# Nine norms between matrix products, each cut into two halves of the tokens

## The chip, the cores and the metric

The kernel runs on one core of a Trainium2 chip. The metric is the device time of one execution in microseconds (us); the time before is the median of three runs. A core has five engines that work beside each other, each through its own instructions in order: TensorE (PE in the profile; its weight loads stand as PEld), VectorE (DVE), ScalarE (ACT), GpSimd (POOL) and SyncE (SP, which here only issues DMAs). They wait for one another through semaphores. SBUF is the memory beside the engines, PSUM the eight banks into which TensorE writes.

## The reference

Two stacks of two layers each on 512 tokens of width 1024, all in float32. A layer of the first stack (a0, a1) is a norm, a projection, two kinds of attention, gates, an output product, a second norm and a feed-forward part. The second stack (b0, b1) adds 256 context tokens (b1 needs them only as keys), scales and shifts its norms by a modulation, and norms each branch again before it is added to x. Cut to the norms and what stands on either side:

```python
def rms_norm(x, g):
    return x * rsqrt(mean(x * x, axis=-1) + EPS) * g

for l in range(2):                                   # a0, a1
    h = rms_norm(x, norm1[l]);  proj = h @ w_in[l]   # then attention and gates
    x = x + merged @ w_o[l]
    h2 = rms_norm(x, norm2[l]); up = h2 @ w_up[l]    # then convolution, gelu
    x = x + hidden @ w_down[l]
x = rms_norm(x, norm_f)                              # joined by ctx for the second stack
for l in range(2):                                   # b0, b1
    h = rms_norm(x, g0) * (1 + scale) + shift;  p = h @ w_in_2[l]
    x = x + rms_norm(y @ w_out_2[l], g1) * gate
    h = rms_norm(x, g2) * (1 + scale2) + shift2; u = h @ w_ffn_in_2[l]
    x = x + rms_norm(hidden @ w_ffn_out_2[l], g3) * gate2
```

## The kernel before

**Layout.** Activations lie turned: 128 of the 1024 features on the partitions, the tokens along the free axis, so x is eight chunks of 128 x 512 (128 x 768 with the context: LAT is tokens 0 to 511, CTXS 512 to 767). A weight matrix comes in slabs of 1024 x 256, 1 MB each. Every product is made of three matmuls in a reduced float32 format: high part by high part, high by low, low by high (`products`, L551 to L555). So both operands are split into a high part (a copy by ScalarE) and the rest (a subtraction).

**Slabs.** For each slab there is a step `Prepare`. SyncE loads it into one of two raw buffers (L468), ScalarE copies the high part (L481) and GpSimd makes the rest (L494, the subtraction is L504) into one of two pairs of split buffers. A split buffer is free again when TensorE has done the last product of the slab before the last; a raw buffer when GpSimd has split its content. `project` (L522) goes through the slabs: a slab is two chunks of output, a chunk is two pieces (`Half`) of four k steps, and each piece handles all tokens. `Prepare` of the next slab stands at the head of a slab. One list of steps is written out for the whole kernel (`order_of_work`), and each engine takes its part of it in the order of that list; a step that waits holds up all that stands behind it on its engine.

**A norm.** Each output chunk of the product in front is taken out of PSUM. ScalarE squares it, VectorE adds the squares over the eight chunks (L680), TensorE sums over the partitions by a product with ones (`Root`, L690), ScalarE takes Ln and Exp for the root (L694). Then for each chunk: a scaling on VectorE (L729 in the first stack, L1839 in the second), the high part on ScalarE, the rest on VectorE (L745, L1858). In the second stack a branch is normed first (L1880 scales it, L1889 on VectorE and L1898 on GpSimd add the chunks to x in turn) and the sum is normed after that. `square_root`, `norm_plain`, `norm_into`, `adaln` and `add_normed` write these steps as one block behind the product in front and ahead of the next one.

**The nine places.** In order of time: 1 norm1 of a0, after x is turned in; 2 norm2 of a0, behind w_o; 3 norm1 of a1, behind down; 4 norm2 of a1, behind w_o; 5 norm_f, the context turned in, the first norm of b0, behind down; 6 branch norm and second norm of b0, behind w_out; 7 branch norm of b0 and first norm of b1, behind ff_out; 8 branch norm and second norm of b1, behind w_out; 9 branch norm of b1 and the output, behind ff_out. At places 5 and 7 SyncE also loads the Fourier matrices (`LoadDft`, L1919, 2.7 MB), after a mark `begins` that all engines have to pass; the product after the norm is `ft`, then come two short Fourier products, then a load of the rotary tables (`LoadRope`, L2104) and the projections `dq` and `dk`, each followed by a rotation (L2118).

Of the kernel before, what the change touches and what calls it, by code (L numbers as in the profile page):

```python
# [15 lines left out]
P = 128  # L16
# [224 lines left out]


# [200 lines left out]
def take_slab(k, name):  # L443
# [3 lines left out]
    slab.n, slab.name, slab.src = n, name, k.sources[name].pop(0)  # L447
# [64 lines left out]
Half = namedtuple("Half", "job a b")  # L512
# [4 lines left out]
def out_of(k, job):  # L517

    return [(k.bank[u.bank][:, 0:t1 - t0], t0, t1, u) for (t0, t1), u in zip(job.spans, job.uses)]


def project(k, name, n_slabs, x, spans, evacuate, chunk0=0, parts=None, reads=1):  # L522
    chunk, piece = chunk0, []
    for s in range(n_slabs):
        slab, steps = take_slab(k, name)
        piece += steps
        for j in range(slab.nf // P):
            for a, b in parts or [(0, slab.nk)]:
                uses = [k.banks.take(reads) for _ in spans]
                job = Job(slab, slice(j * P, (j + 1) * P), a, b, spans, uses, x)  # L530
                yield piece + [Half(job, a, (a + b) // 2)]
                yield [Half(job, (a + b) // 2, b)]
# [18 lines left out]

def products(nc, out, w_hi, w_lo, x_hi, x_lo, first, last):
# [5 lines left out]
def tensor_half(k, pe, st):  # L558
    job = st.job
    if st.a == job.kk0:  # L560
        pe.wait_ge(k.on["weights_hi"].sem, k.on["weights_hi"].at(job.slab.n))
        pe.wait_ge(k.on["weights_lo"].sem, k.on["weights_lo"].at(job.slab.n))
        for u in job.uses:
            wait_drained(k, pe, u)
    for kk in range(st.a, st.b):
        for sem, value in reached(k, job.x.ready[kk]):
            pe.wait_ge(sem, value)
        for out, t0, t1, u in out_of(k, job):
            done = products(k.nc, out, job.slab.hi[:, kk, job.cols], job.slab.lo[:, kk, job.cols],
                            job.x.hi[:, kk, t0:t1], job.x.lo[:, kk, t0:t1], kk == job.kk0, kk == job.kk1 - 1)  # L570
            if kk == job.kk1 - 1:
                done.then_inc(k.full[u.bank].sem, k.full[u.bank].mark(pe, u.full))


def tensor_tokens(k, pe, st):
# [4 lines left out]
    for kk in range(job.kk1):  # L580
        for sem, value in reached(k, job.x.ready[kk]):
# [38 lines left out]
Square = namedtuple("Square", "norm c")  # L620
Root = namedtuple("Root", "norm uses")
# [5 lines left out]
class Norm:  # L627
# [3 lines left out]
    def __init__(self, name, x, ready, spans, temps, rstd, before):  # L631
        self.name, self.x, self.ready, self.spans = name, x, ready, spans
        self.temps, self.rstd, self.before = temps, rstd, before
        self.t0, self.t1 = spans[0][0], spans[-1][1]


def square_root(k, nm):

    steps = [Square(nm, c) for c in range(DC)]
    uses = [k.banks.take() for _ in nm.spans]  # L640
    for u in uses:
        k.banks.give(u)
    return steps + [Root(nm, uses)]


def ahead(n, first, second):
    for c in range(n + 1):
        if c < n:
            yield first(c)
        if c:  # L650
            yield second(c - 1)


def scalar_square(k, act, st):
    nm, c = st.norm, st.c
    n = nm.t1 - nm.t0
    for sem, value in reached(k, nm.ready[c]):
        act.wait_ge(sem, value)
    if c == 0:
        for sem, value in reached(k, nm.before):  # L660
            act.wait_ge(sem, value)
    if c > 2:
        act.wait_ge(k.on["norm_sum"].sem, k.on["norm_sum"].at((nm.name, c - 2)))
    t = nm.temps[0 if c == 0 else 1 + (c - 1) % 2]
    act.activation(t[:, 0:n], nm.x[c][:, nm.t0:nm.t1], ACT.Square).then_inc(
        k.on["norm_square"].sem, k.on["norm_square"].mark(act, (nm.name, c)))


def vector_square(k, dve, st):
    nm, c = st.norm, st.c  # L670
    n = nm.t1 - nm.t0
    if c == 0:
        return
    if c == 1:
        dve.wait_ge(k.on["norm_square"].sem, k.on["norm_square"].at((nm.name, 0)))
    else:
        dve.wait_ge(k.on["norm_sum"].sem, k.on["norm_sum"].at((nm.name, c - 1)))
    dve.wait_ge(k.on["norm_square"].sem, k.on["norm_square"].at((nm.name, c)))
    total, t = nm.temps[0], nm.temps[1 + (c - 1) % 2]
    k.nc.vector.tensor_tensor(total[:, 0:n], total[:, 0:n], t[:, 0:n], ALU.add).then_inc(  # L680
        k.on["norm_sum"].sem, k.on["norm_sum"].mark(dve, (nm.name, c)))


def tensor_root(k, pe, st):
    nm = st.norm
    pe.wait_ge(k.on["norm_sum"].sem, k.on["norm_sum"].at((nm.name, DC - 1)))
    pe.wait_ge(k.loads["masks_in"].sem, k.masks_loaded)
    for (a, b), u in zip(nm.spans, st.uses):
        wait_drained(k, pe, u)
        k.nc.tensor.matmul(k.bank[u.bank][:, 0:b - a], k.ones[:], nm.temps[0][:, a - nm.t0:b - nm.t0],  # L690
                           start=True, stop=True).then_inc(k.full[u.bank].sem, k.full[u.bank].mark(pe, u.full))


def scalar_root(k, act, st):  # L694
    nm = st.norm
    act.wait_ge(k.on["const_zero"].sem, k.on["const_zero"].at("eps"))
    for (a, b), u in zip(nm.spans, st.uses):
        act.wait_ge(k.full[u.bank].sem, u.full)
        act.activation(nm.rstd[:, a:b], k.bank[u.bank][:, 0:b - a], ACT.Ln, scale=1.0 / D, bias=k.eps[:]).then_inc(
            k.drained[u.bank].sem, k.drained[u.bank].mark(act, u.empty))  # L700
        act.wait_ge(k.drained[u.bank].sem, u.empty)
        act.activation(nm.rstd[:, a:b], nm.rstd[:, a:b], ACT.Exp, scale=-0.5).then_inc(
            k.on["norm_root"].sem, k.on["norm_root"].mark(act, (nm.name, a)))


def root_of(k, nm):
    return [(k.on["norm_root"], (nm.name, a)) for a, _ in nm.spans]


def norm_plain(k, name, x, ready, gain, hi, lo, rstd, temps, before):  # L710

    nm = Norm(name, [x[:, c, :] for c in range(DC)], ready, SPAN1, temps, rstd, before)
# [2492 lines left out]
```

## Time and profile before

| | us |
|---|---|
| median of three runs (4521.09 to 4533.52) | 4524.9 |
| the profiled execution | 4516.29 |
| its span, first to last instruction | 4515.0 |

| engine | busy us | share of the span |
|---|---|---|
| TensorE matmuls | 3876.7 | 86% |
| TensorE weight loads | 3140.9 | 70% |
| VectorE | 1572.9 | 35% |
| ScalarE | 1385.7 | 31% |
| GpSimd | 1283.9 | 28% |

The mean granted TensorE clock is 0.902 of 2.4 GHz. Shares are means over stages of different limits: what a norm costs is seen in the stretch around it, where one looks at which engine waits and for what.

### The profile page before, as it was taken

What the parts mean: (1) busy time and instruction counts of PE and PEld (TensorE: products, weight loads), DVE (VectorE), ACT (ScalarE), POOL (GpSimd) and SP (SyncE); (2) the same over time, 40 slices, a digit from 0 to 9 for tenths busy, and PEclk for the clock granted to TensorE, in tenths of its full rate; (3) what the DMA queues carried; (4) which work ended last, traced back from release to release, by engine and by line L of the source; (5) the groups of instructions that cost most, each with busy time, mean ns of one, the idle gap of its engine ahead of it and who ended that gap; (6) DMA issues with size and microseconds to landing.
All of it is one profiled execution on the core that took longest, in us unless ns stands there. A gap on an engine that the chain in (4) does not pass through costs nothing. (4 is left out here: it accounts for less than half of the span.)

```text
span 4515.0 us, 48040 instructions
## 1 busy us (share of the span) xinstructions
PE 3876.7 (86%) x19884; PEld 3140.9 (70%) x19884; DVE 1572.9 (35%) x2513; ACT 1385.7 (31%) x2000; POOL 1283.9 (28%) x496
## 2 busy tenths in 40 slices
PE   7988799989888999787877776999968778877997
PEld 5866688868666888565766665888855567765886
DVE  3322433233224232333555534111133345443113
ACT  3344323233433232333323223221122433323222
POOL 3303344433033443110222222222321013223443
PEclk9998899999988999886789887999988778878998
DMA  3122232221322222100111320111211010111231
GB/s 104 64 88 84 72 103 93 84 84 56 99 75 80 93 93 93 67 24 5 47 61 52 112 81 33 56 59 60 65 55 51 15 33 29 33 34 56 91 102 63
DMA packets 309660, 299.09 MB, mean 66 GB/s; under 512 B 5770, under 2 KB 306884, under 8 KB 308932
## 3 DMA queue, kind: packets, MB, share of 16 engines
q1 hardware_dynamic: 307392, 295.06, 20.2%
q8 instruction: 159, 2.61, 0.3%
q10 hardware_dynamic: 2052, 0.95, 0.1%
q14 instruction: 57, 0.47, 0.0%
HBM read 293.90 MB, written 2.10 MB: 66 GB/s over the span
## 5 line engine op out<-in xcount | busy, mean ns | idle before, releaser
L504 POOL TENSOR_TENSOR w_lo<-w_raw,w_hi 128x2048 fp32r<-128x2048 f32 (+3 forms) x260 | 1022.1, 3931 | 2771.4 <-ACT w_hi L185 2403.4
L553 PE MATMUL banks<-b_h,w_hi 128*128 128x512 f32 (+1 forms) x1664 | 624.3, 375 | 37.9 <-DVE b_h L1858 27.2
L554 PE MATMUL banks<-b_h,w_hi 128*128 128x512 f32 (+1 forms) x1664 | 605.2, 364 | 0.0
L555 PE MATMUL banks<-b_h,w_lo 128*128 128x512 f32 (+1 forms) x1664 | 603.9, 363 | 0.0
L185 ACT ACTIVATE w_hi<-w_raw 128x2048 fp32r<-128x2048 f32 (+3 forms) x260 | 427.2, 1643 | 533.8 <-PE banks L555 467.9
L553 PE MATMUL banks<-a_h,w_hi 128*128 128x512 f32 x1216 | 498.7, 410 | 58.0 <-issue 25.3
L555 PE MATMUL banks<-a_h,w_lo 128*128 128x512 f32 x1216 | 492.8, 405 | 0.0
L554 PE MATMUL banks<-a_h,w_hi 128*128 128x512 f32 x1216 | 489.3, 402 | 0.0
L553 PEld LDWEIGHTS banks<-b_h,w_hi 128*128 128x128 f32 x1664 | 326.0, 196 | 108.5 <-issue 43.5
L555 PEld LDWEIGHTS banks<-b_h,w_lo 128*128 128x128 f32 x1664 | 326.4, 196 | 54.1
L554 PEld LDWEIGHTS banks<-b_h,w_hi 128*128 128x128 f32 x1664 | 326.5, 196 | 52.3 <-issue 3.0
L553 PEld LDWEIGHTS banks<-a_h,w_hi 128*128 128x128 f32 x1216 | 234.6, 193 | 142.7 <-issue 75.7
L554 PEld LDWEIGHTS banks<-a_h,w_hi 128*128 128x128 f32 x1216 | 235.4, 194 | 54.6
L555 PEld LDWEIGHTS banks<-a_h,w_lo 128*128 128x128 f32 x1216 | 234.3, 193 | 55.9
L185 ACT ACTIVATE b_u<-b_u 128x768 f32<-128x768 f32 (+1 forms) x140 | 102.5, 732 | 415.5 <-DVE b_u L2673 389.0
L2702 PE MATMUL banks<-b_u 128*128 128x128 f32 x1120 | 170.7, 307 | 46.6 <-issue 34.6
L2702 PEld LDWEIGHTS banks<-b_u 128*128 128x128 f32 x1120 | 155.6, 217 | 56.1 <-issue 54.0
L553 PE MATMUL banks<-b_hidden,w_hi 128*128 128x512 f32 (+1 forms) x528 | 189.7, 359 | 0.0
L555 PE MATMUL banks<-b_hidden,w_lo 128*128 128x512 f32 (+1 forms) x528 | 188.5, 357 | 0.0
L554 PE MATMUL banks<-b_hidden,w_hi 128*128 128x512 f32 (+1 forms) x528 | 188.0, 356 | 0.0
L553 PE MATMUL banks<-w_hi,b_h 128*128 128x128 f32 (+1 forms) x480 | 148.6, 310 | 0.5 <-issue 0.5
L554 PE MATMUL banks<-w_lo,b_h 128*128 128x128 f32 (+1 forms) x480 | 146.4, 305 | 0.0
(308 smaller groups left out, 6513.5 us busy)
## 6 DMA issues: line engine op xcount, KB each, us to landing
w_raw<-w_in SPq DMA_DIRECT2D x48, 1024.0 KB, 5.2
w_raw<-w_mod SPq DMA_DIRECT2D x48, 1024.0 KB, 5.2
w_raw<-w_up SPq DMA_DIRECT2D x44, 1024.0 KB, 5.1
w_raw<-w_ffn_in SPq DMA_DIRECT2D x40, 1024.0 KB, 5.1
w_raw<-w_in SPq DMA_DIRECT2D x40, 512.0 KB, 3.7
w_raw<-w_down SPq DMA_DIRECT2D x16, 1024.0 KB, 5.0
w_raw<-w_ffn_out SPq DMA_DIRECT2D x16, 768.0 KB, 4.3
w_raw<-w_ffn_out SPq DMA_DIRECT2D x16, 640.0 KB, 4.0
```

Source lines behind the costliest of these rows:

```text
L185: return self.engine.activation(out, in_, func, **kw)
L504: pool.engine.tensor_tensor(k.wlo[slab.split % 2][:, flat], k.raw[slab.n % 2][:, flat], k.whi[slab.split % 2][:, flat].bitcast(F32), ALU.s ...
L553: nc.tensor.matmul(out, w_hi, x_hi, start=first, stop=False)
L554: nc.tensor.matmul(out, w_hi, x_lo, start=False, stop=False)
L555: return nc.tensor.matmul(out, w_lo, x_hi, start=False, stop=last)
L2702: done = k.nc.tensor.matmul(k.bank[use.bank][:, (i - i0) * P:(i - i0 + 1) * P], st.x[:, i * P:(i + 1) * P], st.x[:, i * P:(i + 1) * P], st ...
```

## The change

The product in front of a norm is made in two passes over the tokens (`TwoPasses`): tokens 0 to 255, then 256 to 511 (LAT, then CTXS, where the context still counts). The first pass goes through slabs 0 to 3, the second through slabs 2 and 3, which still lie split, and then 0 and 1, which are loaded and split again. Squares are emitted one chunk behind the product (`Chain.squared`). The other steps of the first half's norm are a list of pieces, dealt out by `beside` at a rate (pieces of norm per piece of product) from the third piece of the second pass on; those of the second half are dealt out beside the first half of the next two slabs (`Group`), which are gone through once for each part of the tokens, with PSUM banks kept. Norms have one token part each, and names by it; an operand of products (`written`) is waited for by token part.

Also: the context is turned in during the feed-forward part of a1; `dq` is projected together with `ft` ahead of the Fourier products, its rotation stays behind `LoadRope`; the output of the second half of tokens is stored last; the feed-forward parts of the second stack go 5, 5, 6, 6 chunks; temporaries lie elsewhere; the set-up of the second stack stands after the first two slabs of a0.

```diff
+class TwoPasses:
+    def pieces(self, n, chain):
+        k, span, piece = self.k, self.passes[n], []
+        if n == 0:
+            self.slabs = []
+            todo = [(s, None) for s in range(4)]
+        else:
+            todo = [(2, self.slabs[2]), (3, self.slabs[3]), (0, None), (1, None)]
+        for s, slab in todo:
+            if slab is None:
+                slab, steps = take_slab(k, self.name, self.slabs[s].src if n else None)
+                piece += steps if n or s < 3 else []
+                self.slabs.append(slab)
+            elif s == 3:
+                piece.append(Prepare(slab.n + 1))
+            for j in range(slab.nf // P):
+                chunk, use = 2 * s + j, k.banks.take()
+                job = Job(slab, slice(j * P, (j + 1) * P), 0, slab.nk, [span], [use], self.x)
+                first, second = halves_of(job)
+                yield piece + first
+                yield second
+                slab.done = use
+                piece = self.evacuate(chunk, n, job) + chain.squared(chunk)
+                k.banks.give(use)
+        yield piece + chain.squared(None)
...
+class Group:
...
+    def pieces(self, t0, t1):
+        k, piece = self.k, []
+        for i, (slab, steps, chunks) in enumerate(self.jobs):
+            if t0 == 0 and i == 0 or t1 >= self.spans[-1][1] and i == 1:
+                piece += steps
...
+def beside(pieces, chain, first, rate):
+    owed = 0.0
+    for i, piece in enumerate(pieces):
+        yield piece
+        owed += rate if i >= first else 0.0
+        while owed >= 1:
+            owed -= 1
+            yield next(chain, [])
+
+def cross(k, ending, chains, group, passes, marks=(), rates=(1.5, 1.5), others=()):
+    yield from ending.pieces(0, chains[0])
+    yield from beside(ending.pieces(1, chains[1]), chains[0], 2, rates[0])
+    yield from chains[0]
+    yield [Mark(name) for name in marks]
+    yield from group_after(k, chains[1], group, passes, rates[1], others)
+
+def group_after(k, chain, group, passes, rate, others=()):
+    group.begin()
+    yield from beside(group.pieces(*passes[0]), chain, 1, rate)
+    yield from chain
+    for span, other in zip(passes[1:], list(others) + [iter(())] * len(passes)):
+        yield from beside(group.pieces(*span), other, 1, rate)
+        yield from other
...
+def added_and_normed(k, tag, l, which, x, y, y_ready, rstd, temps, then, span, before):
...
+    def rest():
+        yield nm.root(k)
+        yield from ahead(DC, *stages, lambda c: nx.square(c))
+        yield from follows            # nx.root, then scaled, high part and rest of each chunk
...
+PASSES = [(0, S // 2), (S // 2, S)]
-FF_PARTS2 = [(0, 6), (6, 6), (12, 5), (17, 5)]
+FF_PARTS2 = [(0, 5), (5, 5), (10, 6), (16, 6)]
... (first_layer)
-    yield from project(k, "w_o", 4, Operand(m.merged[:, 0], m.merged[:, 1], merged_ready), SPAN1, add_to(k, x, added))
-    yield norm2
+    ending = TwoPasses(k, "w_o", ..., PASSES, add_by_pass(k, x, added))
+    group = Group(k, hx, SPAN1, [("up_a", 0, up_a), ("up_v", 0, up_v)])
+    yield from cross(k, ending, [chain for chain, _ in norm2], group, PASSES, [tag + "mixed"])
... (second_layer)
+    passes = spans if sides == 2 else PASSES
+    group = Group(k, hx, spans, [("ft", 0, keep), ("dq", 0, keep_queries)])
+    for i, piece in enumerate(cross(k, ending, chains[0:2], group, normed if sides == 2 else [LAT], [tag + "begins"],
+                                    (1.5, 1.5) if l == 0 else (0.9, 0.7), chains[2:])):
+        yield piece
+        if Mark(tag + "begins") in piece:
+            yield load
+    group = Group(k, hx, spans, [("ff_g", 0, ff_g), ("ff_u", 0, ff_u)])
+    yield from cross(k, ending, [chain for chain, _ in made], group, passes, (), (0.8, 0.7) if sides == 2 else (1.5, 1.5))
+    yield from ending.pieces(0, made[0][0])
+    yield from beside(ending.pieces(1, made[1][0]), chained(made[0][0], outs[0]), 2, 1.3)
+    yield from chained(made[0][0], outs[0])
+    yield from chained(made[1][0], outs[1])
```

## Rows read from the trace of the kernel before

**Rows 1.** The page's busy times; then TensorE's waits: us in total, times, longest.
```profile
PE 3876.7 (86%) x19884; PEld 3140.9 (70%) x19884; DVE 1572.9 (35%) x2513; ACT 1385.7 (31%) x2000; POOL 1283.9 (28%) x496
...
PE banks L690 <- DVE b_n L680: 119.9, 8, 29.8
```

**Rows 2.** Windows over places 1, 2, 5 to 9: length, busy (instructions) by engine, granted clock.
```profile
24.05:47.70 23.65, 10.41 (x28) 5.70 (x27) 16.21 (x26) 14.28 (x23) 0.87 (x1) 0.71 0.17 56
536.50:558.60 22.10, 10.62 (x27) 6.01 (x27) 15.82 (x24) 12.25 (x17) 0.00 (x0) 0.69 0.00 2
...
1820.65:1869.80 49.15, 19.65 (x71) 14.01 (x71) 35.87 (x59) 26.24 (x42) 0.61 (x1) 0.69 0.27 99
2732.85:2795.00 62.15, 18.74 (x56) 12.37 (x55) 47.52 (x67) 28.26 (x42) 10.84 (x5) 0.59 0.00 1
3346.55:3409.70 63.15, 17.84 (x33) 9.08 (x32) 47.87 (x68) 26.92 (x39) 10.42 (x5) 0.53 0.17 61
4075.75:4118.60 42.85, 13.42 (x30) 6.71 (x30) 31.96 (x43) 18.04 (x26) 6.58 (x4) 0.60 0.00 1
4482.70:4515.00 32.30, 9.05 (x35) 6.75 (x34) 19.02 (x24) 8.14 (x12) 6.56 (x4) 0.62 0.16 65
```

**Rows 3.** TensorE's timeline at place 5, products flowing: start, us, operation, shape.
```profile
1869.53 0.28 PE L553 MATMUL banks<-b_h,w_hi 128*128 128x256 f32 x1
...
1869.89 0.40 PE L553 MATMUL banks<-b_h,w_hi 128*128 128x512 f32 x1
...
1870.58 0.28 PE L553 MATMUL banks<-b_h,w_hi 128*128 128x256 f32 x1
```

**Rows 4.** TensorE's timeline at places 2 and 8: the roots.
```profile
542.58 2.08 PE L690 MATMUL banks<-a_t,ones_c 128*128 128x512 f32 x2 [5.93 <-DVE a_t L680]
...
4081.83 2.07 PE L690 MATMUL banks<-b_n,ones_c 128*128 128x512 f32 x2 [5.93 <-DVE b_n L680]
4103.05 2.08 PE L690 MATMUL banks<-b_n,ones_c 128*128 128x512 f32 x2 [19.15 <-DVE b_n L680]
```

**Rows 5.** ScalarE's timeline at place 2.
```profile
544.68 1.28 ACT L181 ACT_TABLE_LOAD   x1 [2.95 <-PE banks L690]
```

**Rows 6.** Groups by shape, the two steps of a slab's split: busy, mean ns.
```profile
L504 POOL TENSOR_TENSOR w_lo<-w_raw,w_hi 128x2048 fp32r<-128x2048 f32 x164 | 755.7, 4608 | 1687.2 <-ACT w_hi L185 1460.9 <-issue 226.3
...
L185 ACT ACTIVATE w_hi<-w_raw 128x2048 fp32r<-128x2048 f32 x164 | 312.8, 1907 | 382.5 <-PE banks L555 333.5 <-DMA w_raw<-w_in 45.5 <-DMA w_raw<-w_out 3.3
```

**Rows 7.** Groups by shape, VectorE's steps with both inputs in SBUF: busy, mean ns.
```profile
L1487 DVE TENSOR_TENSOR a_hidden<-a_cv,a_hidden 128x512 fp32r<-128x512 f32 x44 | 79.6, 1809 | 33.8 <-ACT a_hidden L185 33.8
...
L745 DVE TENSOR_TENSOR a_h<-a_t,a_h 128x512 fp32r<-128x512 f32 x32 | 21.9, 685 | 0.5
...
L1839 DVE SCALAR_TENSOR_TENSOR b_n<-x,gain,b_rstd 128x256 f32<-128x256 f32 x24 | 11.5, 478 | 0.0
```

**Rows 8.** Timelines of VectorE and GpSimd in one stretch of a0's feed-forward part.
```profile
571.65 3.07 DVE L1487 TENSOR_TENSOR a_hidden<-a_cv,a_hidden 128x512 fp32r<-128x512 f32 x1 [0.77 <-ACT a_hidden L185]
...
569.54 4.61 POOL L504 TENSOR_TENSOR w_lo<-w_raw,w_hi 128x2048 fp32r<-128x2048 f32 x1 [5.83 <-ACT w_hi L185]
```

**Rows 9.** DMA issues, with KB of each and median us to landing; then SyncE's timeline.
```profile
w_raw<-w_in SPq DMA_DIRECT2D x48, 1024.0 KB, 5.2
...
b_dftl<-c_dftl SPq DMA_DIRECT2D x2, 2048.0 KB, 7.8
...
1838.68 0.43 SPq L1924 DMA_DIRECT2D b_dftl<-c_dftl  x1
...
1839.63 0.43 SPq L478 DMA_DIRECT2D w_raw<-w_in  x1
```

**Rows 10.** A short wait at TensorE and the granted clock behind it: timeline, then window.
```profile
490.14 0.77 PE L553 MATMUL banks<-a_merged,w_hi 128*128 128x512 f32 x1 [3.67 <-issue]
...
490.00:493.00 3.00, 2.86 (x7) 2.34 (x8) 2.24 (x4) 0.63 (x1) 0.04 (x1) 0.50 0.58 180
```

**Rows 11.** TensorE's timeline at the rotation of b1's queries.
```profile
3447.47 2.07 PE L2118 MATMUL banks<-b_dq,b_rot 128*128 128x512 f32 x2 [5.67 <-ACT b_dq L185]
```

More of the change, by code:

```diff
@@ L646, in ahead, with square, root @@
[L646 to L651, printed above, removed]
+        self.t0, self.t1 = span
+        self.tokens, self.side, self.squares, self.latest = slice(*span), int(span[0] >= S), 0, None
+    def square(self, c):
+        self.squares += 1
+        return [Square(self, self.squares - 1, c)]
+    def root(self, k):
+        use = k.banks.take()
+        k.banks.give(use)
+        return [Root(self, use)]
@@ L706, in root_of @@
[L706 to L712, printed above, removed]
+    act.wait_ge(k.full[use.bank].sem, use.full)
+    act.activation(nm.rstd[:, nm.tokens], k.bank[use.bank][:, 0:nm.t1 - nm.t0], ACT.Ln, scale=1.0 / D,
+                   bias=k.eps[:]).then_inc(k.drained[use.bank].sem, k.drained[use.bank].mark(act, use.empty))
@@ L713, in norm_plain, with halves_ready @@
+    act.wait_ge(k.drained[use.bank].sem, use.empty)
+    act.activation(nm.rstd[:, nm.tokens], nm.rstd[:, nm.tokens], ACT.Exp, scale=-0.5).then_inc(
+        on.sem, on.mark(act, nm.name))
+def halves_ready(k, name):
+    return [[(k.on["h_hi"], (name, c)), (k.on["h_lo"], (name, c))] for c in range(DC)]
+def norm_plain(k, name, x, ready, gain, hi, lo, rstd, temps, span, before):
+    nm = Norm(name, x, ready, span, temps, rstd, before)
     nm.gain, nm.hi, nm.lo = gain, hi, lo
-    steps = square_root(k, nm) + list(ahead(DC, lambda c: Scaled(nm, c), lambda c: Rest(nm, c)))
@@ L715, in norm_plain @@
[L715 removed]
+    def rest():
+        yield nm.root(k)
+        yield from ahead(DC, lambda c: [Scaled(nm, c)], lambda c: [Rest(nm, c)])
+    return Chain(nm, rest()), halves_ready(k, name)
 def vector_scaled(k, dve, st):
@@ new lines, in second_layer, with chained, normed_into, rest @@
+    yield from chained(made[1][0], outs[1])
+def chained(first, second):
+    yield from first
+    yield from second
+def normed_into(k, l, x, x_ready, h, rstd, temps, span, before):
+    nm = Norm(f"norm_f_{span[0]}", x, x_ready, span, temps, rstd, before)
+    nm.gain = lambda c: k.vec("norm_f", c)
+    ready = [[(k.on["x_dve"], (nm.name, c))] for c in range(DC)]
+    nx, follows, h_ready = adaln(k, l, 0, f"b{l}_ada0_{span[0]}", x, ready, h[:, 0], h[:, 1], rstd, temps, span, before)
+    def rest():
+        yield nm.root(k)
+        yield from ahead(DC, lambda c: [NormedX(nm, c)], lambda c: nx.square(c))
+        yield from follows
+    return Chain(nm, rest()), h_ready
```

527 lines of the change are left out of this document (296 added, 231 removed).

## The prediction

> **What bounds the kernel now.** I read the page's engine shares first: TensorE is busy 86% of the span, ScalarE and VectorE about a third, so a change pays by what it takes out of TensorE's waits [rows 1]. Those waits have 119.9 us on roots of the second stack's norms alone [rows 1]: TensorE is waiting for VectorE's sum of squares. Then I cut a window over each of the nine places, from the end of the last product in front to the end of the first chunk behind [rows 2], and took off the products' own time. The reader is to see that VectorE works through these windows while TensorE is busy for a third to a half of them, at a clock of 0.53 to 0.71. A 512-column product issues every 0.23 us and a 256-column one every 0.12 [rows 3], so a chunk is 24 x 0.23 = 5.6 us, or 8.4 with the context. What is lost: place 1, 23.7 - 5.6 = 18; places 2, 3 and 4, 22.1 - 5.6 = 16.5 each (2 shown, 3 and 4 within 0.1 of it); place 5, 49.2 - 8.4 - 1.9 for the context's sixteen transposes (0.12 each at most, as a 256-column product) = 39; place 6, 62.2 - 8.4 = 54; place 7, 63.2 - 5.6 = 57.5; place 8, 42.9 - 5.6 = 37; place 9, the tail, 32. Together 287 us, 6.4% of the span. That is the prize; no part of it needs to stay if the halves cover each other.
>
> **What two passes cost by themselves.** Products: about 1,580 of 512 columns become twice as many of 256. Two of 0.12 for one of 0.23 is 0.00 to 0.01 us each, so 0 to 16 us; taken 8, as the row's last digit can't tell. Slabs: 16 are loaded and split again. Nothing waits for bandwidth, but the split is 1.91 us on ScalarE and then 4.61 on GpSimd [rows 6], 6.5 together after the buffer is free, while a half pass over the other buffer's slab lasts only 48 x 0.12 = 5.7. So each fresh slab in a half pass keeps TensorE waiting some 0.9 us even if both engines start at once; five such slabs at a place of two 256-token passes.
>
> **Who is in the way of whom.** First, VectorE beside GpSimd. A subtraction of 512 columns takes 0.69 us alone, but 1.81 in the mean where it meets a split [rows 7]: it starts at 571.65, 2.1 us into a split, and ends 0.56 after it [rows 8]. So a VectorE step with both inputs in SBUF stands still until the split ends. Every step of a norm but the taking out of PSUM is of this kind. Before, no split ran during a norm; after, one runs for 4.6 of each 6.6 us wherever fresh slabs follow one another. The Trainium skill (SBUF — State Buffer, Who interferes with whom) calls the pair's port an exclusive lock that goes to whoever starts first, GpSimd's loss as well as VectorE's; the row shows VectorE's loss only. By the page each of the 16 new splits would start up to 0.7 us later, 11 us more in the sum; I don't add it.
>
> Second, the order of the list. In the second pass the first norm pieces stand ahead of the split of slab 0, on ScalarE, and the last ones ahead of that of slab 1. **Place 2 by steps**, from the start of the second pass: root after the third piece, 4.3; it takes 1 us, the table load 1.28 [rows 5], Ln and Exp 0.9, so the first scaling is at 7.3. Two scaled chunks later ScalarE copies slab 0's high part, 8.7 to 10.6, though slab 2 was done at 6.3. GpSimd splits to 15.3; TensorE ran out at 12.0: 3.3 lost. VectorE, blocked from 10.7 to 15.3, finishes the eight chunks at about 20.5; only then slab 1's copy, 20 to 21.9, and split, to 26.6; TensorE ran out at 21.0: 5.6 lost. Then 1.4 at the second slab of the next product, two half roots 1.2, first pass 1.0: 12.6. A wait of 3.7 us is followed by 0.50 of the clock, the 1.2 GHz level, for some 3 us [rows 10], so three such waits cost 4.5 more: 17. If the copies and splits came in at once, it would be five waits of 0.9 and the roots: 5.
>
> So I price each place between two ends: **covered** (splits and norm steps fit into one another) and **in line** (each waits for the other).
>
> - Places 2 to 4: lost 5 or 17, gain 11.5 or -0.5 each. I take 3 each, near the end that I can follow step by step: 9.
> - Place 1 has nothing in front to run beside; a half root comes some 3 us earlier, the second half's squares then hold TensorE 2.5 us: 0 to 2, taken 1.
> - Place 6: the chain of 512 tokens from first root to end of the first chunk is 36.8 us at place 8 (4081.8 to 4118.6) [rows 2, 4]. It starts 5.7 into a pass of 22.6, and 5.6 are the chunk's own: 14 us stay uncovered, with the context's end and roots 19. In line, three splits (13.8) and their waits come on top: 39. Gain 35 or 15; taken 23.
> - Place 7: the same chain beside a pass of only 17 (three-quarter slabs): 18.5. Then the Fourier matrices. Their load now stands between the mark and the raw load of the next product's second slab. 2 MB land 7.8 us after issue; the raw slab went out 0.95 later and is 1 MB, 5.2 alone [rows 9]: 12 us after the mark by the sum of the two less that shift, then 6.5 for the split. TensorE has one chunk, 5.6, to do meanwhile: 13 lost. ScalarE stands in that same queue waiting for the raw slab, so the context's chain starts late: 5. 36.5, or 53 with splits in line. Gain 21 or 5; taken 10.
> - Place 5: two norms in a row inside one pass of 17. The second root stands on TensorE behind the tenth piece and holds the second pass: 3 to 12. The Fourier load again, with only 256 columns to do: 13 to 15; second half and context late by 12; rest 1 to 6: 29 to 46. Gain 10 or -7; taken -2.
> - Place 8: four roots in TensorE's own queue, each stopping products until VectorE is there: 22 to 40; gain 15 or -3, taken 3.
> - Place 9: half a chain instead of one behind the last product, less 3 to 8 of waits in the second pass: 9 or 4; taken 6.
> - Rotations: a wait of 5.7 at b1 [rows 11] and one of 2 at b0 go, as the queries are made earlier; but TensorE now meets the rotation directly behind the mark, with the tables' load (some 3 to 5 us) uncovered in either layer. -2 to -8, taken -5.
>
> Sum: 9 + 1 + 23 + 10 - 2 + 3 + 6 - 5 - 8 = **37 us**. The profiled execution, 4516.3, would be 4479; the median lies 8.6 above it, so 4524.9 - 37 = **4488**. Bounds: all covered 34.5 + 2 + 35 + 21 + 10 + 15 + 9 - 2 - 0 = 124.5, so 4400; all in line -1.5 + 0 + 15 + 5 - 7 - 3 + 4 - 8 - 16 = -11.5, so 4536.
>
> **Rivals.** *Covered.* ScalarE and VectorE are idle two thirds of the time [rows 1], and a norm step beside a split may find the gaps: 4400, with 4385 to 4455 as its room. Against it stand [rows 8], and that ScalarE's copies are queued behind norm steps. *Waits change their name.* TensorE's wait for sums of squares becomes one for roots and splits of equal size; the second pass is just stretched by the norm it was to hide: 4525, within 0.3%. Places 5 and 8 look like this already. *Slower: the reloaded slabs.* Place: ScalarE's queue in the second pass, where slab 0's and slab 1's copies stand behind norm steps that stand behind the split before. Price: two waits at each of eight places; in line they are 3.3 and 5.6 at place 2. Where they are no longer than that, the sum stays at the in-line end; it decides from there on. With 1.8 us more per wait (0.8 of wait, 1 at half clock), sixteen of them are 29 us on top: 4565, with 4538 to 4595 as its room. For it: at place 8 a GpSimd addition of the norm stands in the same queue as the split.
>
> **Chances.** The forecast (4455 to 4511) 0.43, covered 0.22, changed names (4511 to 4538) 0.15, slower 0.20. About 0.3% (13.6 us) is what a measurement of this kernel can tell from no change. All of the covered case and the forecast are faster: 0.65; same 0.15; slower 0.20. The range reaches from the covered sum into the slower case, 4400 to 4550.
>
> **What would show it.** Right: TensorE's waits of roots for L680 in the second stack fall from 119.9 us to under 60; a new group of waits of 2 to 8 us at products of slab 0 and 1 in second passes, released by GpSimd's split; VectorE's norm steps with means of 1 us and more where alone one of 256 columns takes 0.48 [rows 7]; a wait of some 13 us for the split at the second slab behind `begins`, twice; places 6 and 7 with most of the gain. Wrong: splits ready before TensorE asks (then it is the covered case), or half-column products at more than 0.12 us, or second passes that stretch beyond 35 us.

## The result: 25 us slower, and the profile after

The changed kernel takes 4549.7 us (median of four runs, 4548.4 to 4557.9) beside 4524.9 for the kernel before, a ratio of 1.0052 with a 95% interval of 1.0038 to 1.0066. The forecast was 4488, faster; the change has the other sign. That the time lies in the stated range of 4400 to 4550, by 0.3 us, is luck: the range reached so far for a rival whose condition did not hold.

The profiled execution after is 4547.1 us long, 32.1 more than that before [rows 1]. Its page, its clock, and the waits of TensorE (line waited at, what for: us in total, times, longest; the last row is from the kernel before, where L553 is the same line):

```profile
span 4547.1 us, 52041 instructions
PE 3905.4 (86%) x21486; PEld 3250.2 (71%) x21486; DVE 1725.2 (38%) x2791; ACT 1442.5 (32%) x2198; POOL 1349.4 (30%) x528
```

```profile
core 0: 4547.1 us, clock 0.909
```

```profile
PE banks L667 <- issue: 132.6, 44, 16.1
PE banks L818 <- DVE b_n L809: 53.0, 9, 12.9
PE banks L667 <- POOL w_lo L507: 9.8, 5, 2.8
PE banks L2286 <- DMA b_rot<-c_rot: 10.6, 2, 5.3
...
PE banks L553 <- issue: 38.3, 12, 8.0
```

The waits for roots of the second stack fell from 119.9 us to 53.0, as forecast. In their place stand waits at the first product of a slab: "L667 <- issue" has 132.6 us, where the same line had 38.3 before; some of both belong to other stages. The waits for the rotation matrix have 10.6. Adding up every gap over 0.3 us on TensorE gives 614.6 us before and 613.9 after: the waits changed their place and kept their sum. The products at full rate are 9.6 us dearer (1,602 of 512 columns at 0.232 became twice as many of 256 at 0.119). What is left is products that take longer than that: for each of 256 or 512 columns after which the next starts more than 1.3 times that interval later, with no wait between them, I add up the excess, and call it that of slow products. The sum is 288 us before and 316 after, and of it 155 and 179 lie in stretches with a granted clock of 0.50, the 1.2 GHz level; so 24 of the 28 more are products at half clock. Together -1 for waits, +10 for products and +28 for slow products make up, within 5 us, the 32. The mean granted clock rose all the same, from 0.902 to 0.909, a point for the last section.

By stage, as time in TensorE's timeline between the first products of two operations that both kernels have; the change reorders the last stack's feed-forward parts (5, 5, 6, 6 for 6, 6, 5, 5), so at the border between places 6 and 7 one output chunk (8.5 us), and between 8 and 9 one (5.6 us), is counted back:

| stage, from its first product | before | after | gain | gain forecast |
|---|---|---|---|---|
| start to the first branch product, layer 0 (place 1) | 450.4 | 452.4 | -2.0 | 1 |
| to the first down product (place 2) | 192.4 | 201.8 | -9.4 | 3 |
| third down to branch, layer 1 (place 3) | 459.1 | 460.0 | -0.9 | 3 |
| to the first down product (place 4) | 192.4 | 205.1 | -12.7 | 3 |
| first to third down, layer 1 | 246.4 | 248.1 | -1.7 | 0 |
| third down to the last value product (place 5, rotation) | 174.0 | 194.5 | -20.5 | -4.5 |
| to the first output projection, layer 0 | 701.6 | 700.9 | 0.7 | 0 |
| to the fourth feed-forward output (place 6) | 641.4 | 621.8 | 19.6 | 23 |
| to the last value product (place 7, rotation) | 190.9 | 193.0 | -2.1 | 7.5 |
| to the first output projection, layer 1 | 534.1 | 537.2 | -3.1 | 0 |
| to the fourth feed-forward output (place 8) | 425.6 | 427.0 | -1.4 | 3 |
| to the end (place 9) | 60.3 | 58.8 | 1.5 | 6 |

(First to third down of layer 0, 246.4 in both, is left out. The forecast's -5 for rotations is put half to place 5, half to place 7; its -8 for products has no stage of its own. The stage between places 7 and 8 is not touched by any edit and still lies between 530.6 and 546.2 in the profiled executions below, so a few us there mean nothing.) Place 6 did what was hoped; places 2, 4 and 5 lost 43 us together. By the two sums above, taken stage by stage, place 2 has 6.7 us more of waits and 1.5 more of slow products, place 4 7.2 and 4.2, place 5 9.1 and 9.5.

**Place 2, where to look.** First TensorE's timeline (start, us, operation, the wait before it and what ended it), then ScalarE's, GpSimd's and VectorE's:

```profile
503.88 0.36 PE L667 MATMUL banks<-a_merged,w_hi 128*128 128x256 f32 x1 [2.19 <-ACT w_hi L185]
539.42 0.55 PE L667 MATMUL banks<-a_merged,w_hi 128*128 128x256 f32 x1 [3.29 <-issue]
550.48 0.36 PE L667 MATMUL banks<-a_merged,w_hi 128*128 128x256 f32 x1 [2.40 <-ACT w_hi L185]
563.99 0.36 PE L667 MATMUL banks<-a_h,w_hi 128*128 128x256 f32 x1 [1.34 <-issue]
585.35 0.47 PE L667 MATMUL banks<-a_h,w_hi 128*128 128x512 f32 x1 [3.85 <-issue]
...
532.76 1.90 ACT L185 ACTIVATE w_hi<-w_raw 128x2048 fp32r<-128x2048 f32 x1
540.03 0.42 ACT L185 ACTIVATE a_h<-a_t 128x256 fp32r<-128x256 f32 x1 [4.76 <-DVE a_t L858]
543.81 1.90 ACT L185 ACTIVATE w_hi<-w_raw 128x2048 fp32r<-128x2048 f32 x1
578.72 1.90 ACT L185 ACTIVATE w_hi<-w_raw 128x2048 fp32r<-128x2048 f32 x1
...
534.80 4.53 POOL L507 TENSOR_TENSOR w_lo<-w_raw,w_hi 128x2048 fp32r<-128x2048 f32 x1 [16.71 <-ACT w_hi L185]
545.83 9.29 POOL L507 TENSOR_TENSOR w_lo<-w_raw,w_hi 128x2048 fp32r<-128x2048 f32 x2 [6.51 <-ACT w_hi L185]
580.75 4.50 POOL L507 TENSOR_TENSOR w_lo<-w_raw,w_hi 128x2048 fp32r<-128x2048 f32 x1 [16.86 <-ACT w_hi L185]
...
535.00 4.60 DVE L874 TENSOR_TENSOR a_h<-a_t,a_h 128x256 fp32r<-128x256 f32 x1 [0.93 <-ACT a_h L185]
546.11 4.55 DVE L809 TENSOR_TENSOR a_t<-a_t,a_t 128x256 f32<-128x256 f32 x1 [0.77 <-ACT a_t L185]
550.59 0.41 DVE L1572 TENSOR_TENSOR x<-x,banks 128x256 f32<-128x256 f32 x1
550.92 4.49 DVE L809 TENSOR_TENSOR a_t<-a_t,a_t 128x256 f32<-128x256 f32 x1
```

The first wait of the second pass, 3.29 at 539.42, is slab 0: copied by ScalarE at 532.76, split by GpSimd from 534.80 to 539.3. Beside that split VectorE's subtraction of 256 columns lasts 4.60 (0.43 where no split runs), so ScalarE has no norm step until 540.03 (its row says 4.76 of waiting), and slab 1's copy, behind the steps that follow, begins at 543.81: the second wait, 2.40 at 550.48. Two more sums of squares then stand through slab 1's and the next slab's split, 4.55 and 4.49. VectorE's addition out of PSUM (550.59) takes its usual 0.41 inside the second of two splits that follow one another (545.83, 4.6 each). The last wait, 3.85 at 585.35, is one that the prediction doesn't have: the slab behind the group. Both weight buffers are held by the group through both of its passes, and when the first comes free, ScalarE's copy stands behind the evacuations of the group's first slab (578.72).

**Place 5, the load in front.** SyncE's queue (start, us, transfer), then ScalarE, VectorE and TensorE:

```profile
1874.77 0.34 SPq L2082 DMA_DIRECT2D b_dft<-c_dft  x1
1875.15 0.43 SPq L2083 DMA_DIRECT2D b_dftl<-c_dftl  x1
1876.10 4.66 SPq L481 DMA_DIRECT2D w_raw<-w_in  x2
...
1887.80 1.91 ACT L185 ACTIVATE w_hi<-w_raw 128x2048 fp32r<-128x2048 f32 x1 [13.63 <-DMA w_raw<-w_in]
1890.56 4.07 DVE L886 SCALAR_TENSOR_TENSOR x<-x,vectors,b_rstd 128x256 f32<-128x256 f32 x1 [15.86 <-ACT b_rstd L185]
1894.44 0.55 PE L667 MATMUL banks<-b_h,w_hi 128*128 128x256 f32 x1 [16.11 <-issue]
```

SyncE stands at the Fourier load until the mark at 1874.8 is reached, and the raw slab goes out behind its three transfers, at 1876.1; the kernel before has the same order [rows 9], with a norm in front that covered it. It has landed at 1887.8; ScalarE has waited 13.63 for it, and with ScalarE the second half's norm (VectorE idle 15.86). TensorE waits 16.11. At place 7 the same wait is 12.07.

### The profile page after: what moved, and what is told of

The parts are those of the page before. It is cut to its first block and busy times, and to the rows that moved or that the text cites. A ratio compares the mean times of both kernels' runs of the same rounds, so it can differ in the third digit from the quotient of the medians.

```text
span 4547.1 us, 52041 instructions
## 1 busy us (share of the span) xinstructions
PE 3905.4 (86%) x21486; PEld 3250.2 (71%) x21486; DVE 1725.2 (38%) x2791; ACT 1442.5 (32%) x2198; POOL 1349.4 (30%) x528
## 5 line engine op out<-in xcount | busy, mean ns | idle before, releaser
L507 POOL TENSOR_TENSOR w_lo<-w_raw,w_hi 128x2048 fp32r<-128x2048 f32 (+3 forms) x276 | 1086.7, 3938 | 2749.4 <-ACT w_hi L185 2392.2
L667 PE MATMUL banks<-b_h,w_hi 128*128 128x512 f32 (+1 forms) x1728 | 637.8, 369 | 72.9 <-issue 38.9
L668 PE MATMUL banks<-b_h,w_hi 128*128 128x512 f32 (+1 forms) x1728 | 618.1, 358 | 0.0
L185 ACT ACTIVATE w_hi<-w_raw 128x2048 fp32r<-128x2048 f32 (+3 forms) x276 | 453.9, 1645 | 434.4 <-PE banks L669 338.3
L667 PE MATMUL banks<-a_h,w_hi 128*128 128x512 f32 (+1 forms) x1344 | 521.7, 388 | 48.0 <-issue 35.7
L669 PE MATMUL banks<-a_h,w_lo 128*128 128x512 f32 (+1 forms) x1344 | 512.3, 381 | 0.0
L668 PE MATMUL banks<-a_h,w_hi 128*128 128x512 f32 (+1 forms) x1344 | 510.0, 379 | 0.0
L667 PEld LDWEIGHTS banks<-b_h,w_hi 128*128 128x128 f32 x1728 | 341.2, 197 | 143.9 <-issue 84.8
L668 PEld LDWEIGHTS banks<-b_h,w_hi 128*128 128x128 f32 x1728 | 341.5, 198 | 49.2 <-issue 2.5
L667 PEld LDWEIGHTS banks<-a_h,w_hi 128*128 128x128 f32 x1344 | 259.1, 193 | 114.1 <-issue 63.3
L669 PEld LDWEIGHTS banks<-a_h,w_lo 128*128 128x128 f32 x1344 | 258.6, 192 | 51.5
L668 PEld LDWEIGHTS banks<-a_h,w_hi 128*128 128x128 f32 x1344 | 259.3, 193 | 48.8
L667 PE MATMUL banks<-b_hidden,w_hi 128*128 128x512 f32 (+1 forms) x576 | 200.9, 349 | 9.7 <-issue 9.1
L667 PE MATMUL banks<-a_hidden,w_hi 128*128 128x512 f32 (+1 forms) x448 | 159.5, 356 | 17.1 <-issue 16.0
L669 PE MATMUL banks<-a_hidden,w_lo 128*128 128x512 f32 (+1 forms) x448 | 158.1, 353 | 0.0
```

Source lines behind the costliest of these rows:

```text
L185: return self.engine.activation(out, in_, func, **kw)
L507: pool.engine.tensor_tensor(k.wlo[slab.split % 2][:, flat], k.raw[slab.n % 2][:, flat], k.whi[slab.split % 2][:, flat].bitcast(F32), ALU.s ...
L667: nc.tensor.matmul(out, w_hi, x_hi, start=first, stop=False)
L668: nc.tensor.matmul(out, w_hi, x_lo, start=False, stop=False)
L669: return nc.tensor.matmul(out, w_lo, x_hi, start=False, stop=last)
```

## The experiments

Times are medians; ratios are to the kernel before, measured beside it on the same chip. "Less" and "more" are differences of ratios times 4524.9 us; the changed kernel is at 1.0052. By the intervals of the ratios such a difference is known to some 8 to 10 us.

**Load order.**

```
         yield piece
+        if late:
+            yield late.pop()
         if Mark(tag + "begins") in piece:
-            yield load
+            late.append(load)
```

> The changed kernel with one step moved: the load of the Fourier matrices stands one piece later in the list, so in SyncE's queue behind the raw load of the group's second slab. Theory (queue order): the waits of 16.1 us (at 1894) and 12.1 us (at 3429) fall to 1 to 3 us each, as the raw slab no longer lands behind 2 MB, and ScalarE's stop of 13.6 us goes with them; with the half clock behind them 20 to 30 us less than the changed kernel's 4549.7, so 4520 to 4530. Rival (the wait changes its name): TensorE then meets the second half's norm, which is not ready either; the two waits are replaced by waits for h of about the same size, and the gain is under 8 us.

4519.1 us, ratio 0.9978 (0.9968 to 0.9987): 33 us less, a little more than expected. The Fourier load stands behind the piece that prepares the group's second slab. In SyncE's queue the raw slab is out by 1861.1 (two issues in 9.58 us), 18 us ahead of the mark, and the wait on TensorE is 2.43:

```profile
1851.50 9.58 SPq L481 DMA_DIRECT2D w_raw<-w_in  x2
1879.25 0.34 SPq L2082 DMA_DIRECT2D b_dft<-c_dft  x1
...
1885.24 0.36 PE L667 MATMUL banks<-b_h,w_hi 128*128 128x256 f32 x1 [2.43 <-issue]
```

The stage of place 5 is 13.4 us shorter (181.1), that of place 7 14.1 (178.9). The rival falls: what TensorE then meets (2.68 for the second half's h) was there before too.

**Keys first.**

```
 def inputs():
     yield [LoadRope(m, start)]
+    yield from project(k, "dk", ...)
     for chunk, job in queries: yield rope(m.dq, chunk, job)
-    yield from project(k, "dk", ...)
```

> As a_dft_behind_raw, and the key products stand ahead of the rotation of the queries, so the rotary tables load beside them. Theory: the two waits of 5.3 us for the rotation matrix go, with some half clock behind them; 8 to 14 us less than a_dft_behind_raw. Rival: TensorE waits for something else at the same place (the copies of the keys, the slab behind); under 4 us.

4510.1 us, 0.9955 (0.9938 to 0.9971): 10 less than the kernel above, as expected and little more than the intervals. The waits for the rotation matrix (10.6) are gone; those for the copies of the keys grow from 1.3 to 6.7.

**No reload.**

```
-  todo = [(2, slabs[2]), (3, slabs[3]), (0, None), (1, None)]
+  todo = [(2, slabs[2]), (0, slabs[2]), (3, slabs[3]), (1, slabs[3])]
```

> The changed kernel without the reload: the second pass makes chunks 0 and 1 of its tokens from slab 2 and chunks 2 and 3 from slab 3, so no slab is loaded or split a second time (the second half of the tokens gets the wrong weights there: this part of the computation is left out). The second pass still has all its products and the norm beside it. Theory (the reloaded slabs are the loss): the waits at them, 34 us in the sum of the eight places (2.2 to 5.0 each), go with some 15 us of half clock; 35 to 50 us less than 4549.7, so 4500 to 4515. Rival (the norm's chain is the bound, the slabs only stand in its shade): the waits turn up at the roots and at the next products, and the gain is under 20 us.

4492.8 us, 0.9918 (0.9903 to 0.9932): 61 less, more than expected. Place 2 goes from 201.8 to 190.8, place 4 from 205.1 to 194.7, place 8 from 427.0 to 418.2. So 61 us hang on the sixteen reloads, 3.8 each, with what they do to the norm beside them. This alone doesn't say by which way.

**Splits on VectorE.**

```
 reloaded slabs and the group's two slabs:
-  gpsimd.tensor_tensor(w_lo, raw, w_hi, subtract)
+  vector.tensor_tensor(w_lo, raw, w_hi, subtract)
```

> The changed kernel with the low parts of the reloaded slabs and of the group's two slabs made by VectorE in place of GpSimd, so that no split of GpSimd runs beside the norm steps of a second pass or of the group. Estimate for one such split on VectorE: four times a subtraction of 512 columns, about 2.3 us (0.69 each with its fixed part). Theory (VectorE standing still beside GpSimd is the loss): the norm steps go back to 0.4 to 0.5 us, a slab is ready 1.9 + 2.3 = 4.2 us after its copy can start, less than a half pass of 5.7, and most of the 34 us at reloaded slabs goes; 20 to 40 us less than 4549.7. Rival (ScalarE's program order is the loss): the copies still start late, the waits shrink only by the 2.2 us by which the split is shorter, and VectorE's queue has 7 us more at each place; between 10 us less and 10 us more.

4518.8 us, 0.9975 (0.9964 to 0.9986): 35 less. VectorE makes a split in 2.29 us, as estimated. The total is the theory's, but place 2, 2.8 us shorter, looks like the rival: the wait at slab 0 falls from 3.29 to 1.02, by as much as the split is shorter, and the one at slab 1 doesn't, for the copy still stands behind the norm's steps (ScalarE, then TensorE):

```profile
545.04 1.90 ACT L185 ACTIVATE w_hi<-w_raw 128x2048 fp32r<-128x2048 f32 x1
...
549.43 0.36 PE L677 MATMUL banks<-a_merged,w_hi 128*128 128x256 f32 x1 [3.97 <-issue]
```

**Copies first.**

```
 second pass: Prepare of a reloaded slab with the last half chunk of the
 slab whose buffer it takes (was: one piece later, behind its evacuation)
 Group.pieces:   -  piece += steps     +  piece = steps + piece
 places 2 to 4:  -  rates (1.5, 1.5)   +  rates (0.8, 1.5)
```

> The changed kernel with another order on ScalarE alone: in second passes the copy of a reloaded slab's high part stands one piece earlier and ahead of that piece's evacuations and norm steps, behind the group the copy of the next slab stands ahead of the evacuations of the group's first slab, and at places 2 to 4 the norm steps are dealt out at 0.8 in place of 1.5 a piece, so that fewer of them stand ahead of the copies. All work is kept, GpSimd's splits too. Theory (ScalarE's program order is a loss of its own): the second of the two waits at reloaded slabs at places 2 to 4 (2.4, 3.7, 5.0) falls to about 1, and the two waits of 3.86 behind the groups at 585 and 1496 go; with half clock 13 to 22 us less than 4549.7. Rival (VectorE beside GpSimd is all of it): the copies come earlier, but VectorE stands still all the same and the waits move; under 6 us.

4537.0 us, ratio 1.0023 (1.0014 to 1.0033): 13 less, the low end of what the order was to bring. The wait behind the group falls from 3.85 to 1.08 and the one at slab 0 to 0.65, but slab 1 keeps 3.28, and the waits at the group's two slabs are now 2.62 and 1.66 (none and 1.34 in the changed kernel), so a part has moved, as the rival says: with GpSimd's split beside them the norm's steps are late, and the copy with them.

```profile
535.60 0.36 PE L666 MATMUL banks<-a_merged,w_hi 128*128 128x256 f32 x1 [0.65 <-issue]
544.88 0.55 PE L666 MATMUL banks<-a_merged,w_hi 128*128 128x256 f32 x1 [3.28 <-issue]
```

Neither of the two alone takes the second wait away: 3.97 with the first, 3.28 with the second.

**One pass at places 2 to 4.** All 512 tokens in one pass, both halves' squares beside it; the first half's norm behind it with nothing beside, the second beside the group.

```
-    ending = TwoPasses(k, "w_o", ..., PASSES, add_by_pass(k, x, added))
+    ending = OnePass(k, "w_o", ..., add_by_pass(k, x, added), added)
 the same for layer 0's third down; in OnePass, behind each chunk:
+    piece += chains[0].squared(chunk) + chains[1].squared(chunk)
```

> The changed kernel with one pass over all 512 tokens in front of the norms at places 2, 3 and 4 alone; the norm stays in two halves, the first half behind the pass, with nothing beside it, the second beside the first pass of the next products. Theory (there the second pass hides less than its reloads cost): a half chain exposed costs about 12 us (sum, root, table, 8 steps of 0.73) where the kernel loses 25, 18 and 29 now; with the 3.9 behind the group still there, 10 to 25 us less than 4549.7. Rival (half a norm behind the pass is as dear as the whole was): no less than now, within 6 us.

4538.9 us, 1.0023 (1.0013 to 1.0034): 13 less. Stages 2 and 4 take 197.9 and 197.7, better than two passes (201.8, 205.1) and still 5 worse than the kernel before (192.4). A half norm exposed costs 5.6 us of waits (1.79 for the root, 3.81 for h) where the whole one cost 10.9 before; the group behind it adds 1.89 and 3.85 at its slabs, and those give it back.

**All together**, with two passes and with one at places 2 to 4. The edits above in one kernel, and

```
 splits on VectorE:
-  reloaded slabs, group's slabs
+  reloaded slabs, group's slabs, slabs 1 to 3 of the first pass
```

> All of it together: the Fourier load behind the raw slab, keys ahead of the rotation of the queries, splits of the ending's slabs (the first pass's too, but for its first slab) and of the group on VectorE, copies first on ScalarE. Theory (the losses are separate, so the gains add): 30 + 9 + 31 for the parts as measured alone, and 8 to 15 for the order and the first pass's slabs: 4465 to 4480. Rival (they overlap: each fix exposes the next wait): 4490 to 4510.

4441.8 us (4436.7 to 4448.5), ratio 0.9814 (0.9799 to 0.9829): 108 less than the changed kernel and 84 less than the kernel before, the best of all here and with the whole computation. That is 23 us below what was expected.

```profile
span 4447.2 us, 52042 instructions
```

```profile
PE banks L676 <- issue: 55.0, 26, 8.0
PE banks L827 <- DVE b_n L818: 51.2, 9, 12.5
```

The waits at slabs fall from 132.6 to 55.0; the roots keep 51.2, all but 1.5 of it at places 5 to 8, where a chain of two norms is longer than what runs beside it.

> As f_all_two_passes, with one pass at places 2, 3 and 4. If reloads are cheap once VectorE splits and the copies come first, two passes hide the half norm and this is 5 to 20 us slower than f_all_two_passes. If a short chain isn't worth two reloads, it is 5 to 15 us faster.

4445.7 us, 0.9821 (0.9807 to 0.9836): the same within the intervals, between the two cases of the expectation. With the reloads mended, two passes at places 2 to 4 are worth no more than one.

**Splits back to GpSimd**, first those of the first pass, then all:

```
-  slabs 1 to 3 of the first pass on VectorE
 and in the second kernel also
-  reloaded slabs, group's slabs on VectorE
```

> f_all_two_passes with the first pass's slabs 1 to 3 split by GpSimd again, as in the changed kernel. Theory: a split of 6.5 us against a half pass of 5.7 costs the first pass 2.2 and 1.1 us at places 2 and 4 and as much at the others, with some half clock: 8 to 18 us more than f_all_two_passes. Rival: the first pass's slabs are in the shade of waits that are there anyway; under 4 us.

> The Fourier load behind the raw slab, keys first and copies first, with all splits on GpSimd. If order and splitting engine are separate losses: 43 + 13 less than 4549.7, 4490 to 4500, so about as far above k_all_but_first_pass as d_split_on_vector is below the changed kernel (31). If a copy that comes first only lets GpSimd's split stop VectorE earlier, the order brings little without VectorE's splits: 4500 to 4512, and 40 to 50 above k_all_but_first_pass.

4464.7 us, 0.9861 (0.9844 to 0.9877), and 4499.0, 0.9940 (0.9925 to 0.9954). The first pass's slabs are worth 21 us, a little more than expected: at place 2 waits of 2.18 and 1.08 are back. Between the two kernels lie 36 us, as many as VectorE's splits brought alone (35), and load, keys, order and splits add up (33.5 + 10.4 + 13.1 + 34.8 = 92, measured 86). So over the kernel the losses are separate, as far as the intervals can tell. At places 2 and 4, whose stages scatter by 3 us between kernels with the same work there, the mean is 204.0 with neither (the changed kernel and the first two experiments), 199.0 with the splits, 199.8 with the order and 192.2 with both.

**GpSimd busy beside.**

```
 the kernel of all together, and behind each split of VectorE:
+  gpsimd.tensor_tensor(raw, raw, raw, subtract)    # the slab's raw copy, no longer read
```

> f_all_two_passes, and GpSimd makes a subtraction of the split's size on the raw slab, whose content is no longer wanted, behind each split of VectorE: no step of the kernel needs its result, but GpSimd is busy beside the norms as before (the next raw load into that buffer waits for it, as it waited for the split). Theory (VectorE stands still beside GpSimd): norm steps with both inputs in SBUF take up to 4.6 us again, the chains of the places grow by one to three such stops, 20 to 45 us more than f_all_two_passes. Rival (what counted was only that the slab's own split is 2.3 us in place of 4.6): within 6 us of f_all_two_passes.

4543.8 us, 1.0034 (1.0020 to 1.0047): 100 us more than without it, two to five times what was expected. The idle work stands behind 56 slabs: 36 of 2048 columns, with a mean of 3.75 us, and 20 of 1536 with 2.81. Beside it (GpSimd, then VectorE) two scalings, which take 0.87 in the kernel without it, take 4.11:

```profile
538.15 3.60 POOL L505 TENSOR_TENSOR w_raw<-w_raw 128x2048 f32<-128x2048 f32 x1 [12.65 <-DVE w_lo L523]
...
538.32 4.11 DVE L875 SCALAR_TENSOR_TENSOR a_t<-x,vectors,a_t 128x256 f32<-128x256 f32 x2
```

The mean of a sum of squares of 256 columns at places 1 to 4 tells the same (line, operation, count, busy, mean ns) in the changed kernel, with all mended, and with GpSimd busy again:

```profile
L809 DVE TENSOR_TENSOR a_t<-a_t,a_t 128x256 f32<-128x256 f32 x56 | 57.6, 1029 | 7.3 <-ACT a_t L185 6.7
```
```profile
L818 DVE TENSOR_TENSOR a_t<-a_t,a_t 128x256 f32<-128x256 f32 x56 | 23.7, 423 | 5.3 <-ACT a_t L185 4.6
```
```profile
L826 DVE TENSOR_TENSOR a_t<-a_t,a_t 128x256 f32<-128x256 f32 x56 | 50.6, 904 | 9.2 <-ACT a_t L185 8.6
```

So VectorE standing still is shown as a cause, by work that no step needs, and the rival falls. A part of the 100 isn't VectorE's: the next raw load waits for the idle work too, and ScalarE's waits for raw slabs grow from 75 to 88 us over the kernel. From place 6 on the additions that GpSimd makes for the norms also stand behind the idle work in its queue. What these make of the 100 was not separated; places 2 to 4, where GpSimd has no step of the norm, lost 14.4, 11.2 and 12.8 us.

**All together, no reload.** The edit of the second pass from above, in the kernel of all together; of the pass's preparations only that of the group's slab is left, behind the pass's second slab.

> f_all_two_passes without the reload, as in c_no_reload (the second half of the tokens gets the wrong weights in two slabs of four). Theory (with VectorE's splits and the copies first the reloads lie beside products): 0 to 10 us less than f_all_two_passes, where the same cut took 57 from the changed kernel. Rival (a reload has its price whoever splits it): 25 us less or more.

4397.3 us, 0.9713 (0.9699 to 0.9728): 46 less than with the reload. The theory fails and its rival holds: a reload that no longer stops anybody for long has its price still. By the sums of the first section 21 us of it are waits and 20 are slow products, these in stretches at half clock. Each reload takes 1.9 us of ScalarE and 2.3 of VectorE, the two engines that make the norm, and place 8 gives most (9 us); whether it is one of the two engines, or the group's slab that is ready sooner, was not tried.

## Why the prediction was wrong, step by step

**Right.** Products of 256 columns: 9.6 us for a forecast of 8. Roots: 53.0 for "under 60". The two waits behind the mark: 16.1 and 12.1 for "some 13, twice", with ScalarE in the same queue. VectorE standing still until GpSimd's split ends: 4.60 in 4.53. ScalarE's order: slab 0's wait of 3.3 was measured as 3.29, the next product's second slab with 1.34 for 1.4. Place 6: 19.6 for 23. These mechanisms were there, each with its row. Of the other signs named, one failed and one showed: place 7, which was to have most of the gain with place 6, lost 2.1, and the second pass of place 8 stretched to 37.4 us, where more than 35 was to be a sign of being wrong.

**The step that failed** is the one that turned them into numbers: "so I price each place between two ends", with the in-line end as the worst. Measured against these ends (the rotation's 2.5 taken off at places 5 and 7), place 1 gave -2.0 (ends 2 and 0), place 2 -9.4 (11.5 and -0.5), place 3 -0.9 and place 4 -12.7 (the same), place 5 -20.5 (7.5 and -9.5), place 7 -2.1 (18.5 and 2.5), place 9 1.5 (9 and 4); only 6 and 8 lie between theirs. The in-line end was no end, for three reasons:

- *A queue that the walk left out.* The walk of place 2 stops at the group's second slab. Behind the group stands one more slab, whose buffer is held through both passes and whose copy stands behind two evacuations: 3.85 at places 2 and 4 each. The first pass was put at 1.0 and took 3.25 (2.19 and 1.06): 0.9 a slab holds only where the copy starts at once.
- *The clock, charged at three places.* 4.5 us were put to each of places 2 to 4 and nothing to the others. Over the kernel, slow products cost 28 us more, and most of it elsewhere: 9.5 at place 5, 3.5 at place 7, 2.8 and 2.9 at places 8 and 9, but 1.5, 0.0 and 4.2 at places 2 to 4, which had nearly as much of it before. What one wait brings is seen at place 2, in the windows behind the wait of 3.29 up to the next wait, and behind the next (window: length, busy of five engines with their instructions, granted clock, the DMA's share and rate):

```profile
539.40:542.80 3.40, 3.38 (x16) 3.40 (x17) 3.20 (x10) 1.50 (x4) 0.00 (x0) 0.50 0.69 217
542.80:547.90 5.10, 5.10 (x34) 5.07 (x33) 3.98 (x7) 3.20 (x6) 2.07 (x1) 0.73 0.19 63
550.50:556.30 5.80, 5.80 (x48) 5.80 (x49) 5.57 (x5) 0.84 (x2) 4.62 (x1) 1.00 0.57 185
```

  3.4 us at 0.50, the 1.2 GHz level, then 5.1 at 0.73: one slab's 48 products take 8.5 us, where the next slab's take 5.8 at 1.00. A clock of 0.73 over 5.1 us is 2.7 us of half clock, so behind this wait it lasted some 6 us, twice as long as behind the wait of 3.67 before [rows 10], and behind the wait of 2.40 there was none. The waits themselves are more: gaps over 0.6 us are 200 before and 231 after.
- *Place 5, mis-sized.* 29 to 46 lost was the forecast; 39 + 20.5, less the 3.4 by which the rotation's wait grew, is 56. Its largest waits (3.16, 5.27, 4.86, 16.11, 2.68) had nearly all been named, but the slow products, 19 us in this stage before and 28 after (5 and 15 of them at half clock), had not.

**The values between.** "I take 3 each, near the end that I can follow step by step": the walk's own result was 17 lost against 16.5 before, so -0.5, and the 3.5 on top at each of places 2 to 4 had no row. At places 7 and 9 too the value between the ends has no row for it. With the in-line ends throughout the sum is the 4536 of the text, 11.5 slower; the stages show 32.0. The main differences: places 2, 4 and 5 lie 8.9, 12.2 and 11.0 below their in-line ends and place 7 4.6 below, place 6 lies 4.6 above; the 16 us that the sum holds for products apart are in the stages' own figures. At places 2 and 4 the walk left out 3.85 behind the group and 2.2 in the first pass, and had slab 1's wait at 5.6, where 2.40, 3.68 and 5.04 were measured at places 2 to 4.

**The rivals.** "Waits change their name" was the best of the four in its mechanism: the sums of waits are 614.6 and 613.9. But 4549.7 lies above its room, which ended at 4538. "Slower: the reloaded slabs" had the right place, and the reloads are the largest single cause (61 us), but not its condition: waits at reloaded slabs were to be 1.8 us longer than the walk's 3.3 and 5.6; they are 3.29 and 2.40 at place 2, 3.29 and 5.04 at place 4. What carried the time over the bound was the waits that the walk left out, at places 2 and 4, and at place 5 waits and slow products in equal parts. The 4400 of "covered" was not reached with the whole computation: the kernel with all the edits stands at 4442, and without the reloads, which leaves a part out, at 4397.

The Trainium skill (SBUF — State Buffer, Who interferes with whom) calls the port pair an exclusive lock, held for whole instructions, and exempts steps with one input in SBUF. The traces agree: 4.60 beside 4.53 where both inputs are in SBUF, 0.41 inside a split where one is in PSUM. GpSimd's loss, the other half of that rule, is too rare to move the mean of its split, 4.61 us before [rows 6] and after, but single rows have it: a split that starts 0.20 us into a VectorE step (at 3385.18, place 7), with two more such steps right behind, takes 6.11.

## What to carry to other kernels

When work is moved under other work, walk every queue that serves both until it is empty again, the slab behind the last pass included, and charge the clock at every place that waits. A bound is an end only if its walk goes that far; where one end has a walk and the other a hope, forecast the walk. A helper engine's long step beside a chain of short ones is no free step: give it to the engine that is short with it, and put the copy that feeds it ahead of all that may be late.

## What the runs showed that was not expected

- Less low clock can cost more. Mean granted clock rose from 0.902 to 0.909, while products in stretches at half clock cost 179 us more than their interval, for 155 before. Before, the waits were long (29.8 us at one root), and much of the low clock passed while TensorE stood; after, as many us of waiting come in more and shorter pieces. The trace has 883 us at the 1.2 GHz level before, in 314 of which no product ran, and 832 after, with 245. That this is how the 24 us came about is read from these sums; no run changed the clock alone.
- Idle work of GpSimd, 3.75 or 2.81 us a time and needed by nobody, moved the kernel by 100 us. VectorE makes in 2.29 us the split for which GpSimd needs 4.61, so it has less to do when it makes the split itself than when it stands through GpSimd's.
- A reload of weights whose waits are nearly gone still costs 46 us in sixteen, 2.9 each.
